# Spreading the key transposes of a joint attention stage over all eight steps of a unit

**Trace summary.** The page is one execution under the profiler, slowest core; times in us unless marked ns, Lnnn a source line. Parts: engine busy times, 40 slices in busy tenths (PEclk is TensorE's granted clock), DMA queues, the critical chain, the costliest instruction groups (busy, mean ns, idle before and its releaser), DMA issues. The chain is left out here.

```text
span 3819.8 us, 62972 instructions
## 1 busy us (share of the span) xinstructions
PE 3445.8 (90%) x25000; PEld 2941.0 (77%) x25000; DVE 1599.7 (42%) x2920; ACT 1120.7 (29%) x2298; POOL 256.8 (7%) x340
## 2 busy tenths in 40 slices
PE   8988488877999999997899798988878899999997
PEld 7866366656999999996789656665557899999997
DVE  5318366544333333335231256565633333333334
ACT  4215144533212121113222245454433221112211
POOL 2310000014000000003000000000003100000003
PEclk9999599988999999999899899998989999999999
DMA  5447588543211111112553598887742311111102
GB/s 172 121 134 163 148 255 276 186 171 116 66 44 33 40 48 44 33 44 81 152 175 120 172 302 286 282 288 239 246 161 99 90 43 44 33 55 44 33 22 105
DMA packets 399665, 493.22 MB, mean 129 GB/s; under 512 B 69745, under 2 KB 251537, under 8 KB 399313
## 3 DMA queue, kind: packets, MB, share of 16 engines
q1 hardware_dynamic: 399456, 490.36, 41.1%
HBM read 407.10 MB, written 84.10 MB: 129 GB/s over the span
## 5 line engine op out<-in xcount | busy, mean ns | idle before, releaser
L2507 DVE TENSOR_TENSOR f_gated<-f_gated,f_up 128x384 f32<-128x384 f32 x132 | 73.1, 554 | 740.3 <-ACT f_gated L2440 740.3
L2606 PE MATMUL f_gate<-m_ht_hi,f_w_hi 128*128 128x384 f32 x1056 | 354.8, 336 | 26.1 <-DVE f_w_lo L2499 26.1
L2531 DVE TENSOR_TENSOR f_y<-f_y,f_down 128x512 f32<-128x512 f32 x396 | 269.7, 687 | 229.5 <-PE f_down L2619 229.4
L2606 PE MATMUL f_gate<-m_ht_lo,f_w_hi 128*128 128x384 f32 x1056 | 354.4, 336 | 0.0
L2606 PE MATMUL f_gate<-m_ht_hi,f_w_lo 128*128 128x384 f32 x1056 | 354.3, 336 | 0.0
L2606 PE MATMUL f_up<-m_ht_hi,f_w_lo 128*128 128x384 f32 x1056 | 352.7, 334 | 0.0
L2606 PE MATMUL f_up<-m_ht_hi,f_w_hi 128*128 128x384 f32 x1056 | 352.7, 334 | 0.0
L2606 PE MATMUL f_up<-m_ht_lo,f_w_hi 128*128 128x384 f32 x1056 | 352.7, 334 | 0.0
L2619 PE MATMUL f_down<-f_wo_hi,f_act_hi 128*128 128x512 f32 x792 | 313.3, 396 | 10.7 <-DVE f_y L2531 9.3
L2619 PE MATMUL f_down<-f_wo_hi,f_act_lo 128*128 128x512 f32 x792 | 309.9, 391 | 0.0
L2619 PE MATMUL f_down<-f_wo_lo,f_act_hi 128*128 128x512 f32 x792 | 309.5, 391 | 0.0
(11 more groups left out here) (387 smaller groups left out, 6801.6 us busy)
## 6 DMA issues: line engine op xcount, KB each, us to landing
jc_kc<-in_cache_c_k SPq DMA_DIRECT2D x64, 1024.0 KB, 10.1
jc_vc<-in_cache_c_v SPq DMA_DIRECT2D x64, 1024.0 KB, 9.0
f_raw<-in_w_ffn_in SPq DMA_DIRECT2D x88, 512.0 KB
jb_kc<-in_cache_b_k SPq DMA_DIRECT2D x32, 1024.0 KB, 10.4
jb_vc<-in_cache_b_v SPq DMA_DIRECT2D x32, 1024.0 KB, 9.1
f_raw_o<-in_w_ffn_out SPq DMA_DIRECT2D x22, 1024.0 KB, 6.4
f_raw<-x SPq DMA_DIRECT2D x18, 512.0 KB, 4.0
abp_raw<-in_w_ab_in SPq DMA_DIRECT2D x32, 256.0 KB, 3.0
```

The source lines that it names most:

```text
L2507: dve.tensor_tensor(prod[:, b], silu[:, b], up[:, q, 0:gw], ALU.mult).then_inc(prod_done, 1)
L2531: dve.tensor_tensor(part, part, down[:, half, :], ALU.add).then_inc(added, 1)
L2606: last = pe.matmul(acc[:, q, 0:gw], a[:, s, k, u, :], b[:, k, token], start=(k == 0 and j == 0), stop=(k == KT - 1 and j == 2))
```

**Old kernel.**

| what | value |
| --- | --- |
| time, median of 3 runs | 3825.99 us (3821.55 to 3829.9) |
| the profiled execution's own time | 3821.55 us |
| its span in the trace | 3819.8 us |
| mean granted TensorE clock | 0.948 |
| TensorE matmul busy | 3445.8 us (90%) |
| VectorE busy | 1599.7 us (42%) |
| ScalarE busy | 1120.7 us (29%) |
| key transposes, both stages | 384, first at 469.8 us, last at 2779.5 us |

**Task.**

```python
def _fox_attend(q, k, v, cq, ck, qpos, kpos):          # differential attention has the same shape
    scores = jnp.einsum('bthd,bshd->bhts', q, k).astype(jnp.float32) * SCALE
    scores = scores + jnp.moveaxis(cq, 1, 2)[..., :, None] - jnp.moveaxis(ck, 1, 2)[..., None, :]
    mask = kpos[None, :] <= qpos[:, None]
    p = jax.nn.softmax(jnp.where(mask, scores, NEG_INF), axis=-1)
    return jnp.einsum('bhts,bshd->bthd', p.astype(v.dtype), v)

# sample: q (8, 16, heads, 64), k and v = concatenate([cache (8, 2048, ...), new frames (8, 16, ...)], axis=1)
# prompt: q, k, v (1, 1024, heads, 64), causal (by chunk in the differential attention)
```

**Modification.** Before, a steady unit turned four tiles of the next unit's keys in each of steps 5, 6 and 7, two of its own in each of steps 3 and 4, and none in steps 0 to 2. After, it turns two tiles in every step: tiles 4 to 15 of its own keys in steps 0 to 5, and tiles 0 to 3 of the next keys in steps 6 and 7. The first unit turns its own 16 tiles in steps 2 to 5, as before but three ahead of the reciprocal and one behind it instead of two and two; of the next unit's keys it turns four tiles instead of twelve. Number and form of the instructions stay the same, and so does every wait.

```diff
-    ahead = {5: range(0, 4), 6: range(4, 8), 7: range(8, 12), 3: range(12, 14), 4: range(14, 16)}
-
-    def turns_at(u, s):
-        if u == 0 and s < 6:
-            return [(0, t) for t in range(4 * s - 8, 4 * s - 4) if t >= 0]
-        if u == 0:
-            return [(1, t) for t in range(6 * s - 36, 6 * s - 30)]
-        return [(u if s < 5 else u + 1, t) for t in ahead.get(s, ())]
-
@@ turn_keys is unchanged; new behind it @@
+            def turn_ahead(u, t):
+                if u == 0 and t < parts * per:
+                    if t % 2 == 1 and t >= 2 * per:
+                        turn_keys(0, 2 * t - 15)
+                elif u < U or t >= parts * per:
+                    turn_keys(u + t // (parts * per), t % (parts * per))
+
@@ the loop of VectorE @@
                     maximum(n + 3)
                     if 1 <= u <= U and s == 6:
                         scale_output(u - 1)
-                    turns = turns_at(u, s)
-                    for v, t in turns[:len(turns) // 2]:
-                        turn_keys(v, t)
+                    if u == 0 and 2 <= s < 6:
+                        turn_keys(0, 4 * s - 8)
+                        turn_keys(0, 4 * s - 7)
+                        turn_keys(0, 4 * s - 6)
+                    turn_ahead(u, 2 * s + 4)
                     if u < U and s == 3:
                         turn_new(u)
...
                     invert(n)
-                    for v, t in turns[len(turns) // 2:]:
-                        turn_keys(v, t)
+                    turn_ahead(u, 2 * s + 5)
                     if 1 <= u <= U and s == 7:
                         copy_out(u - 1)
```

**Effect.** Slower: a run takes 1.4% more time than it did.

| what | before | after |
| --- | --- | --- |
| time, median | 3823.93 us (4 runs, 3821.55 to 3829.9) | 3879.3 us (4 runs, 3874.07 to 3884.12) |
| ratio | | 1.0142, 95% interval 1.0124 to 1.0162 |
| span of the profiled execution | 3819.8 us | 3876.9 us |
| TensorE matmul busy | 3445.8 us | 3472.6 us |
| VectorE busy | 1599.7 us | 1585.0 us |

The kernel became 55 us slower. VectorE did slightly less work in time; TensorE, with the same 25000 matmuls, was busy 26.8 us longer.

A forecast was written before the change was run, and what follows sets the result against it. The prediction took nearly saturated VectorE in steps 0 to 2, with TensorE waiting, as the bound: 22 units x 1.4 = 31 us slower, less 1 to 3 us per stage perhaps given back; forecast 3855 us, range 3838 to 3878.

The forecast's parts named there:

- the limit in steps 0 and 1: VectorE in steps 0 to 2 of a steady unit: nearly saturated, without a pause from 2482.41 to 2486.6, TensorE waiting for it.
- TensorE's wait grows by 1.4 us: Step 1's attention product: two transposes ahead of the output scaling, 2 x 0.7 = 1.4 us, added to a 0.81 us wait.
- the delay is passed on through ScalarE: Step 2's scores and turned probabilities come 1.4 us later, so ScalarE starts the 2.02 us sample exponential 1.4 us later.
- the second path, by the sample maxima: Three transposes, 2.1 us, delay the sample maxima; 2.1 us of slack between 2486.7 and 2488.8, so it adds nothing.
- each unit gets 1.4 us longer: Units 1 to 7 of the first joint stage and 1 to 15 of the second: 22 x 1.4 = 31 us.
- the first units give back 1 to 3 us in each stage: First unit loses eight early transposes of the next keys, 5.6 us of VectorE; may give back 1 to 3 us per stage.
- the waits inside the sample product: TensorE's 7.2 us of waits inside the sample product; some of them may absorb a little of the added time.
- The other side: Transpose burst in steps 5 to 7 holds the sample stream; evening it shortens units about 0.5 us, 3814 us; faster 0.06.

**Why the prediction had the direction and the place, but half the size.**

The main cause of the 55 us: two of the moved key transposes stand in VectorE's list ahead of the scaled prompt output in step 0 of each steady unit. TensorE's wait for that output grew by 1.2 us (in the second stage, jc, from 0.8 to 2.0 us; in the first, jb, from 1.1 or 1.4 to 2.3 or 2.6 us), and behind it TensorE's clock fell from 2.4 to 1.2 GHz in 21 of 22 steady units. Over the program TensorE waited 23.6 us longer for these outputs, and the same matmuls took 26.8 us longer. With only this pair taken back, the kernel took 1.0001 times the time of before (0.9974 to 1.0028); with only this pair added to the kernel before, it took 1.0108 times (1.0059 to 1.0156).

1. **That VectorE, 42% busy overall, is the limit in steps 0 and 1 was right.** Before, it worked there without a pause for over 4 us (2482.41 to 2486.6 us in one unit), and each transpose put there shifts what follows. After, the pair stands at 2518.11 and 2519.97 us, and the scaled output behind it.

2. **That TensorE's wait grows by 1.4 us was nearly right.** It grew by 1.2 us, from 0.81 to 1.99, because what follows a transpose starts 0.62 us after it and not 0.7. Over both stages the waits for the scaled outputs went from 32.6 to 56.2 us, by 23.6 us; the forecast for the 22 steady units was 31 us.

3. **That the delay is passed on through ScalarE was right.** The prediction said that the 1.77 us wait for the sample exponential would not swallow it, because that exponential itself waits for TensorE's turned probabilities. The wait is 1.77 us after as well. The Trainium skill (PSUM — Partial Sum Buffer, section "Engine vs sequencer instructions") says that matmuls start and complete in program order; the trace agrees: the exponential that the next scores had to wait for was done at 2520.36 us, yet they started at 2523.47, behind the late product.

4. **That the second path, by the sample maxima, has slack was right.** VectorE's maxima feed the same sample exponential. After, their last result was there 3.0 us before the exponential began. With the transposes of steps 1 and 2 kept and those of step 0 removed, no loss was measured (ratio 1.0001, 0.9974 to 1.0028).

5. **That each unit gets 1.4 us longer, and nothing more, was wrong; this is the step that missed.** The sum, 22 units at 1.4 us, had no term for the work behind the wait; it took that to run at the clock of before. Measured, undisturbed units of jc at a granted clock of 1.00 took 37.0 to 37.4 us before (5 of 13), and 39.3 to 41.4 us after at 0.96 to 0.92 (9 of 13). TensorE was busy 33.35 us with the 500 matmuls of a unit before and 35.05 or 36.28 us after; over the program 3445.8 against 3472.6 us for the same 25000. So 26.8 us of the loss are the same matmuls taking longer, by the additional stretches at half clock, and 23.6 us are waiting. In the trace of after a stretch at 0.50 sets in within 2 us of the end of this wait in 14 of the 15 steady units of jc; in the trace of before, in none, nor with the pair taken back. In jb it is 7 of 7 after and none before. The trace of before held the warning: behind the 1.77 us wait for the sample exponential the clock fell in 5 of 15 steady units of jc, and an otherwise undisturbed unit took 38.5 us with such a fall instead of 37.0.

6. **The cause of the fall is the idle time, as far as the runs can tell.** With the same lateness of VectorE, but 1.1 us of TensorE's wait filled with repeated matmuls, the ratio was 1.0049 (1.0027 to 1.0071) instead of 1.0142, and right behind this wait the clock stayed at 1.00 in all 15 steady units of jc. It was not cured for good: in 9 of them it fell some 6 us later, behind the wait for the sample exponential. With one transpose in step 0 the wait in jc was 1.40 us, the clock fell behind it in 1 of 15 units and the ratio was 1.0036 (1.0013 to 1.0059). So the response is not linear. In jc a wait of 0.8, 0.9 or 1.4 us cost itself, one of 2.0 us cost itself and about 1.5 us more. The Trainium skill (TensorE: Matmul & The Clock Gate, section "HAM oscillation — how this bites in real kernels") describes compute bursts with a wait in every turn of a loop, where the clock falls back each time. The waits there are of about 3 to 5 us; this case's rows show the pattern already with waits of 2.0 us, one stretch at 0.50 right behind them in 14 of 15 units.

7. **That the first units give back 1 to 3 us in each stage held at its lower end in the first stage and not in the second.** VectorE had 5.6 us less to do there. In the first unit of jb a wait of 0.94 us for the scaled output, behind six early transposes, is gone, and the two halves of the key scores start 7.0 us apart instead of 8.0. In jc no such wait was there to lose: the stretch from the first key scores to the first turned sample output took 58.5 us both times. It holds one wait that grew by 1.2 us, but its matmuls took 53.1 us before, with one more fall of the clock, and 51.5 us after. Nor did the waits inside the sample product absorb anything: in jc they rose from 7.2 to 10.7 us.

8. **The other side, that an even spread would help, found no support.** VectorE's idle stretch ahead of the output copy only grew, from 3.33 to 4.96 us, and the 0.49 us wait of step 7 stayed. It stands 12 times in jc before, not 16 times as the prediction counted, and 13 times after.

What stays open: the kernel before with six repeated matmuls in its own 0.8 us wait took 1.0171 times its time (1.0107 to 1.0236). The rows put this on waits of about 2 us inside the sample product (15.9 us in 7 waits between 2240 and 2800 us), with slow stretches of up to 20.5 us behind such waits. Each such wait ended 1.2 to 1.7 us after a 16,384-byte packet of the instruction queue, so TensorE most likely waited for instructions; why these waits grew is not shown. Because of this the filled run can't be read as an exact split between waiting and clock; the busy times of TensorE give that split, for one execution of each kernel.

**What to carry to other kernels.**

An even spread of work over the steps of a loop is not a balanced one: ask in which steps the engine has no pause, and what stands behind the insertion point in its list. Here two 0.7 us operations at one point cost most of 55 us, and four others of the same kind, placed behind that point, cost nothing measurable. When a change lengthens an idle stretch of TensorE in every turn of a loop, don't price it by the wait alone: compare the granted clock and the duration of the same matmuls behind waits of that length elsewhere in the trace, and give the range a side for it.

**What the runs showed of the hardware.**

- The clock's response to a wait per unit was steep, but no clean line. The level of 1.2 GHz set in within about 2 us of the end of TensorE's wait for the scaled output in step 1 this often: waits of 0.8 to 1.4 us, in 1 of 74 units (kernel before, pair taken back, and in jc wait filled and one transpose); of 1.6 or 1.7 us, in none of 6; of 1.9 us, in 3 of 4; of 1.98 us with one transpose in jb, in 1 of 4; of 2.0 us in jc, in 28 of 30; of 2.3 to 2.6 us, in 12 of 14. The wait ahead of the sample exponential's product, about 1.77 us in every kernel, was followed by it in 4 to 9 of 15 units of jc.
- At that level the ten output products took 2.37 us instead of 1.27, and a unit of jc about 1.5 us more for each fall.
- Units of about 46 to 51 us in place of 37 to 41 turn up in jc in six of the seven traces (one of 47.8 us at 0.79 before, one of 50.8 us at 0.76 after), behind a wait inside the sample product that no semaphore explains.
- All 57 waits of TensorE over 0.6 us in the two stages without a named releaser ended 1.2 to 1.7 us after a 16,384-byte packet of the instruction queue had landed, while nine in ten of those packets were followed by no such wait.
